# Even layer's pooling and convolution beside its input projection; the experts' gate multiplied into split rows

### What is the reference?

```python
def moe_swiglu(h, w_router, w_gate, w_up, w_down):
    logits = jnp.einsum('bsd,de->bse', h, w_router).astype(jnp.float32)
    top_v, top_i = lax.top_k(logits, TOP_K)
    wts = jax.nn.softmax(top_v, axis=-1)
    gates = jnp.sum(jax.nn.one_hot(top_i, N_EXPERTS, dtype=jnp.float32) * wts[..., None], axis=-2)
    ...
        a = jnp.einsum('sd,edf->sef', hb, w_gate)
        u = jnp.einsum('sd,edf->sef', hb, w_up)
        act = jax.nn.silu(a) * u * gb[:, :, None]
        return jnp.einsum('sef,efd->sd', act, w_down)
...
def causal_pool_mixer(u, pool_w, pool_scale):
    ...
    for gi, w in enumerate(POOL_WINDOWS):
        cg = csum[:, :, gi]
        shifted = jnp.pad(cg, ((0, 0), (w, 0), (0, 0)))[:, :S]
        cnt = jnp.minimum(t1, w).astype(jnp.float32)
        means.append((cg - shifted) / cnt[None, :, None])
    pooled = jnp.stack(means, axis=2).astype(u.dtype)
    y = jnp.einsum('bsgc,gcd->bsgd', pooled - ug, pool_w)
    return y.reshape(B, S, POOL_WIDTH) * pool_scale

def even_mixer(h, w_in, conv_w, pool_w, pool_scale, w_out):
    z = h @ w_in
    g_b, g_c, xa, xb = jnp.split(z, [SC_WIDTH, 2 * SC_WIDTH, 3 * SC_WIDTH], axis=-1)
    ya = g_b * causal_dwconv(g_c * xa, conv_w)
    yb = causal_pool_mixer(xb, pool_w, pool_scale)
    return jnp.concatenate([ya, yb], axis=-1) @ w_out
```

### What does the change do?

The even layer's input projection now makes its columns in the order pooling part, gate of the convolution's input, convolution's input, output gate. Pooling runs on VectorE after the first tile, its products on TensorE ahead of the third tile, their scaling on ScalarE and the convolution on VectorE in the fourth. The first two weight blocks of the output projection are split in the fourth tile, too. What is left behind the projection: multiplying the convolution by its gate, and the high parts (now on ScalarE) and low parts of the mixed rows, in four pieces that release the output projection one by one; its rows are taken in the order in which the pieces come. For the experts, the gate is applied to the expert's rows as a column (a row sum of the swapped gate matrix), the scaled rows are split into a high and a low part, and `combine` becomes a 0/1 matrix; the scatter is two rounded products in place of one fp32 product. The high buffers of some projections are reassigned.

```diff
--- before.py
+++ after.py
@@ -1875,11 +1875,56 @@
 POOL_WINDOWS = (2, 4, 8, 16)
 
 
-def even_dve(c, dve, st):
-    for sem, v in st['evacuated']:
-        dve.wait_ge(c.s[sem], v)
+class RowsFrom:
+
+
+    def __init__(self, view, first, k):
+        self.view, self.first, self.k = view, first, k
+
+    def __getitem__(self, at):
+        p, rows, cols = at
+        lo = (rows.start + self.first) % self.k
+        return self.view[p, lo:lo + rows.stop - rows.start, cols]
+
+
+def even_pool_dve(c, dve, p):
+
+    tile_evacuated(c, dve, p, 0)
+    for g, w in enumerate(POOL_WINDOWS):
+        x, cs, d = c.zT[:, 12 + g, :], c.work[:, 0:S], c.eq[:, 0:S]
+        c.vstep(dve.tensor_tensor_scan(cs, c.ones[:, 0:S], x, 0.0, ALU.mult, ALU.add))
+        c.vstep(dve.tensor_tensor(d[:, w:], cs[:, w:], cs[:, 0:S - w], ALU.subtract))
+        c.vstep(dve.tensor_tensor(d[:, 0:w], cs[:, 0:w], c.inv1[:, 0:w], ALU.mult))
+        c.vstep(dve.tensor_tensor(x[:, 0:w], d[:, 0:w], x[:, 0:w], ALU.subtract))
+        c.vstep(dve.scalar_tensor_tensor(x[:, w:], d[:, w:], 1.0 / w, x[:, w:], ALU.mult, ALU.subtract))
+        dve.sem_inc(c.s['ev_pooled'], 1)
+
+
+def even_pool_pe(c, pe):
+    for g in range(4):
+        pe.wait_ge(c.s['ev_pooled'], g + 1)
+        mm = pe.matmul(c.pb[g // 2][:, (g % 2) * S:(g % 2) * S + S], c.wpool[:, g, :], c.zT[:, 12 + g, :],
+                       start=True, stop=True)
+        if g % 2:
+            mm.then_inc(c.s['ev_product'], 1)
+
+
+def even_scale_act(c, act):
+
+    for g in range(4):
+        if g % 2 == 0:
+            act.wait_ge(c.s['ev_product'], g // 2 + 1)
+        sc = COL1['ev_pool_scale_2'] + g
+        act.activation(c.zT[:, 12 + g, :], c.pb[g // 2][:, (g % 2) * S:(g % 2) * S + S], ACT.Copy,
+                       scale=c.col1[:, sc:sc + 1]).then_inc(c.s['ev_scaled'], 1)
+
+
+def even_conv_dve(c, dve, p):
+
+    tile_evacuated(c, dve, p, 1)
+    tile_evacuated(c, dve, p, 2)
     flat = c.zT[:, :, :].rearrange('p m t -> p (m t)')
-    gb, gc, xa = flat[:, 0:4 * S], flat[:, 4 * S:8 * S], flat[:, 8 * S:12 * S]
+    gc, xa = flat[:, 4 * S:8 * S], flat[:, 8 * S:12 * S]
     c.vstep(dve.tensor_tensor(gc, gc, xa, ALU.mult))
     for m in range(4):
         u, y = c.zT[:, 4 + m, :], c.zT[:, 8 + m, :]
@@ -1887,39 +1932,54 @@
         c.vstep(dve.tensor_scalar(y, u, w[2], None, ALU.mult))
         for lag in (1, 2):
             c.vstep(dve.scalar_tensor_tensor(y[:, lag:], u[:, 0:S - lag], w[2 - lag], y[:, lag:], ALU.mult, ALU.add))
-    hi, lo = (b[:, 0:4, :].rearrange('p m t -> p (m t)') for b in (c.hT, c.hL))
-    c.vstep(dve.tensor_tensor(lo, gb, xa, ALU.mult))
-    c.vstep(dve.tensor_copy(r32(hi), lo))
-    c.vstep(dve.tensor_tensor(r32(lo), lo, high(hi), ALU.subtract))
-    for g, w in enumerate(POOL_WINDOWS):
-        x, cs, d = c.zT[:, 12 + g, :], c.work[:, 0:S], c.L[:, g * S:g * S + S]
-        c.vstep(dve.tensor_tensor_scan(cs, c.ones[:, 0:S], x, 0.0, ALU.mult, ALU.add))
-        c.vstep(dve.tensor_tensor(d[:, w:], cs[:, w:], cs[:, 0:S - w], ALU.subtract))
-        c.vstep(dve.tensor_tensor(d[:, 0:w], cs[:, 0:w], c.inv1[:, 0:w], ALU.mult))
-        c.vstep(dve.tensor_tensor(d[:, 0:w], d[:, 0:w], x[:, 0:w], ALU.subtract))
-        dve.scalar_tensor_tensor(d[:, w:], d[:, w:], 1.0 / w, x[:, w:], ALU.mult, ALU.subtract)\
-           .then_inc(c.s['ev_pooled'], 1)
-    for b in range(2):
-        dve.wait_ge(c.s['ev_product'], b + 1)
-        for g in (2 * b, 2 * b + 1):
-            sc = COL1['ev_pool_scale_2'] + g
-            c.vstep(dve.tensor_scalar(c.hL[:, 4 + g, :], c.pb[b][:, (g % 2) * S:(g % 2) * S + S], c.col1[:, sc:sc + 1],
-                                      None, ALU.mult))
-        hi, lo = (x[:, 4 + 2 * b:6 + 2 * b, :] for x in (c.hT, c.hL))
-        c.vstep(dve.tensor_copy(r32(hi), lo))
-        dve.tensor_tensor(r32(lo), lo, high(hi), ALU.subtract).then_inc(c.s['ev_mixT'], 1)
-
-
-def even_pe(c, pe, st):
-    for g in range(4):
-        pe.wait_ge(c.s['ev_pooled'], g + 1)
-        mm = pe.matmul(c.pb[g // 2][:, (g % 2) * S:(g % 2) * S + S], c.wpool[:, g, :], c.L[:, g * S:g * S + S],
-                       start=True, stop=True)
-        if g % 2:
-            mm.then_inc(c.s['ev_product'], 1)
-
-
-
+
+
+def even_fill(c, p, st):
+
+    def pe_pool(pe):
+        even_pool_pe(c, pe)
+
+    def act_last(act):
+        even_scale_act(c, act)
+        for i in range(2):
+            first_split(c, act, st['out'], i)
+
+    def dve_last(dve):
+        even_conv_dve(c, dve, p)
+        for i in range(2):
+            first_split(c, dve, st['out'], i)
+    return {('dve', 1): lambda dve: even_pool_dve(c, dve, p), ('pe', 2): pe_pool, ('act', 3): act_last,
+            ('dve', 3): dve_last}
+
+
+EV_PARTS = ((12, 0), (14, 2), (8, 4), (10, 6))
+
+
+def even_act(c, act, st):
+    act.wait_ge(c.s['proj_done'], 2 * st['last'] + 2)
+    act.wait_ge(c.s['ev_scaled'], 4)
+    for i, (at, to) in enumerate(EV_PARTS):
+        if i >= 2:
+            act.wait_ge(c.s['ev_gated'], i - 1)
+        act.activation(r32(c.hT[:, to:to + 2, :]), c.zT[:, at:at + 2, :], ACT.Copy).then_inc(c.s['ev_hi'], 1)
+
+
+def even_dve(c, dve, st):
+    for sem, v in st['evacuated']:
+        dve.wait_ge(c.s[sem], v)
+
+    def low(i):
+        at, to = EV_PARTS[i]
+        dve.wait_ge(c.s['ev_hi'], i + 1)
+        dve.tensor_tensor(r32(c.hL[:, to:to + 2, :]), c.zT[:, at:at + 2, :], high(c.hT[:, to:to + 2, :]), ALU.subtract)\
+           .then_inc(c.s['ev_mixT'], 1)
+    low(0)
+    low(1)
+    for m in (0, 2):
+        signal(dve, dve.tensor_tensor(c.zT[:, 8 + m:10 + m, :], c.zT[:, 8 + m:10 + m, :], c.zT[:, m:m + 2, :], ALU.mult),
+               c.s['ev_gated'], m // 2 + 1)
+    low(2)
+    low(3)
 
 
 def xa_stage(core, ready):
@@ -2355,7 +2415,7 @@
 
 
 MOE_COUNTS = dict(onehot=N_EXP, gathered=4 * N_EXP, hTa=4 * N_EXP, hTb=4 * N_EXP, hLe_sum=4 * N_EXP, sums=N_EXP, ye=N_EXP,
-                  swapped=N_EXP, combined=N_EXP, scat=NT * N_EXP) | {name: MOE_STEPS * N_EXP for name in
+                  swapped=N_EXP, gcol=N_EXP, ye_lo=N_EXP, combined=N_EXP, scat=NT * N_EXP) | {name: MOE_STEPS * N_EXP for name in
                                  ('gu', 'down', 'silu', 'act', 'T_hi', 'turned', 'actT')}
 
 
@@ -2536,12 +2596,13 @@
         mm.then_inc(E['down'], 1)
 
     def scatter(e):
-        pe.wait_ge(E['ye'], e + (1 + moe_before(p, 'ye')))
+        pe.wait_ge(E['ye_lo'], e + (1 + moe_before(p, 'ye_lo')))
         pe.wait_ge(E['combined'], e + (1 + moe_before(p, 'combined')))
         for n in range(NT):
             for h in range(2):
-                mm = pe.matmul(c.pb[2 * n + h][:, :], c.combine[:, n * P:n * P + P], c.ye[:, h * 512:h * 512 + 512],
-                               start=False, stop=True, skip_group_check=True)
+                for part in (c.ye, c.yeL):
+                    mm = pe.matmul(c.pb[2 * n + h][:, :], r32(c.combine[:, n * P:n * P + P]),
+                                   r32(part[:, h * 512:h * 512 + 512]), start=False, stop=True, skip_group_check=True)
             mm.then_inc(E['scat'], 1)
 
     def swap(e, before):
@@ -2676,12 +2737,14 @@
     def take_sum(e):
         act.wait_ge(E['down'], (e + 1) * MOE_STEPS + moe_before(p, 'down'))
         for h in range(2):
-            ins = act.activation(c.ye[:, h * 512:h * 512 + 512], c.pb[4 + h][:, :], ACT.Copy)
+            ins = act.activation(r32(c.ye[:, h * 512:h * 512 + 512]), c.pb[4 + h][:, :], ACT.Copy, scale=c.gcol[:, 0:1])
         ins.then_inc(E['ye'], 1)
+
     def take_more(e, half, g, last):
         if g == GATHERS:
             act.wait_ge(E['swapped'], e + (1 + moe_before(p, 'swapped')))
-            act.activation(c.combine[:, :], later_gather(c), ACT.Copy).then_inc(E['combined'], 1)
+            act.activation(c.work[:, :], later_gather(c), ACT.Copy, accum_out=c.gcol[:, 0:1]).then_inc(E['gcol'], 1)
+            act.wait_ge(E['gcol'], e + (1 + moe_before(p, 'gcol')))
         elif not last:
             take_gather(e + 1, 1 - half, g, later_gather(c))
     hi(0, 0, 0)
@@ -2747,8 +2810,21 @@
 
             dve.tensor_tensor(c.goh[:, :, :], c.onehot[half], c.gates[:, :, bass.ds(e, 1)].broadcast_to([P, NT, P]),
                               ALU.mult).then_inc(E['sums'], 1)
+        if g == GATHERS:
+            dve.wait_ge(E['gcol'], e + (1 + moe_before(p, 'gcol')))
+            dve.tensor_scalar(r32(c.combine[:, :]), later_gather(c), 0.0, None, ALU.is_gt).then_inc(E['combined'], 1)
+
+    def take_low(e):
+
+        dve.wait_ge(E['ye'], e + (1 + moe_before(p, 'ye')))
+        for h in range(2):
+            v = slice(h * 512, h * 512 + 512)
+            ins = dve.scalar_tensor_tensor(r32(c.yeL[:, v]), c.pb[4 + h][:, :], c.gcol[:, 0:1], high(c.ye[:, v]),
+                                           ALU.mult, ALU.subtract)
+        ins.then_inc(E['ye_lo'], 1)
 
     def next_one_hot(e, half, known):
+        take_low(e)
         if known is None:
             one_hot(e + 3, half)
     lo(0, 0, 0)
@@ -2766,7 +2842,7 @@
```

(34 more changed lines are left out.)

### What does the profiler show before the change?

The page is one execution under the profiler, slowest core; times in us unless marked ns, Lnnn a source line. Parts: engine busy times, 40 slices in busy tenths (PEclk is TensorE's granted clock), DMA queues, the critical chain, the costliest instruction groups (busy, mean ns, idle before and its releaser), DMA issues.

```text
span 2633.0 us, 30681 instructions
## 1 busy us (share of the span) xinstructions
PE 2290.3 (87%) x11133; PEld 1885.7 (72%) x11133; DVE 1855.3 (70%) x1946; ACT 1335.1 (51%) x1430; POOL 55.8 (2%) x130
## 2 busy tenths in 40 slices
PE   3836899784799999999999999997589999777998
PEld 3725788673677787878787878777477888666786
DVE  7877677677588887888798888875645546565454
ACT  2413333352357776777677777763244435344443
POOL 2000000000000000000000000000000000000000
PEclk9956999896799999999999999998799999898999
DMA  8740578550169998999999999994224554322453
GB/s 295 276 147 1 203 279 308 197 184 1 48 241 343 338 347 307 349 340 345 313 348 340 344 349 347 341 339 167 96 80 134 185 191 157 112 96 80 148 187 136
DMA packets 412855, 595.17 MB, mean 226 GB/s; under 512 B 20315, under 2 KB 327750, under 8 KB 412742
## 3 DMA queue, kind: packets, MB, share of 16 engines
q1 hardware_dynamic: 407040, 586.55, 64.4%
q10 hardware_dynamic: 5702, 7.04, 0.8%
HBM read 592.47 MB, written 1.05 MB: 225 GB/s over the span
## 4 chain that ended last, share of the span: by engine, by line
PE 69%; DVE 13%; DMA 6%; ACT 4%; issue 3%; SPq 1%; POOL 0%; DVEq 0%; ACTq 0%; POOLq 0%
PE bank L136 20%; PE bank L137 20%; PE bank L138 20%; DMA ring<-in_moe_w_up 4%; DVE ring_rounded L693 2%; DMA ring<-in_ffn_w_down 2%; PE bank L1738 1%; PE bank L2543 1%; PE bank L2503 1%; PE bank L2524 1%; DVE ada L907 1%; PE bank L1195 1%; DVE ring_rounded L291 1%; ACT PT_rounded L685 1%; ACT zT_rounded L685 1%
## 5 line engine op out<-in xcount | busy, mean ns | idle before, releaser
L136 PE MATMUL bank<-ring_rounded,hT_rounded 128*128 128x512 f32 (+3 forms) x944 | 375.3, 398 | 28.0 <-DVE ring_rounded L291 16.9
L693 DVE TENSOR_TENSOR ring_rounded<-ring,z_rounded 128x2048 fp32r<-128x2048 f32 x148 | 339.0, 2292 | 74.2 <-ACT z_rounded L685 71.9
L136 PE MATMUL bank<-ring_rounded,z_rounded 128*128 128x512 f32 x896 | 365.0, 407 | 11.9 <-issue 6.8
L693 DVE TENSOR_TENSOR ring_rounded<-ring,zT_rounded 128x2048 fp32r<-128x2048 f32 x145 | 332.3, 2292 | 53.0 <-ACT zT_rounded L685 52.1
L685 ACT ACTIVATE z_rounded<-ring 128x2048 fp32r<-128x2048 f32 x148 | 283.4, 1916 | 36.6 <-DMA ring<-in_moe_w_up 28.8
L685 ACT ACTIVATE zT_rounded<-ring 128x2048 fp32r<-128x2048 f32 x145 | 277.9, 1917 | 46.2 <-DMA ring<-in_moe_w_up 20.4
L136 PE MATMUL bank<-ring_rounded,L_rounded 128*128 128x512 f32 x712 | 285.7, 401 | 16.4 <-DVE ats_rounded L826 11.8
L137 PE MATMUL bank<-zT_rounded,ats_rounded 128*128 128x512 f32 x600 | 235.4, 392 | 0.0
L136 PEld LDWEIGHTS bank<-ring_rounded,hT_rounded 128*128 128x128 f32 x944 | 182.3, 193 | 65.3 <-issue 24.5
L136 PEld LDWEIGHTS bank<-ring_rounded,z_rounded 128*128 128x128 f32 x896 | 169.6, 189 | 53.8 <-issue 9.6
L138 PE MATMUL bank<-zT_rounded,L_rounded 128*128 128x512 f32 x488 | 191.8, 393 | 0.0
(11 more groups left out here) (488 smaller groups left out, 4881.2 us busy)
## 6 DMA issues: line engine op xcount, KB each, us to landing
ring<-in_moe_w_gate SPq DMA_DIRECT2D x224, 512.0 KB, 5.1
ring<-in_moe_w_up SPq DMA_DIRECT2D x224, 512.0 KB, 6.9
ring<-in_moe_w_down SPq DMA_DIRECT2D x224, 512.0 KB, 7.8
ring<-in_ffn_w_gate_up SPq DMA_DIRECT2D x88, 512.0 KB, 4.9
ring<-in_ffn_w_down SPq DMA_DIRECT2D x66, 512.0 KB, 7.7
ring<-in_w_ada SPq DMA_DIRECT2D x48, 512.0 KB, 7.1
ring<-in_w_in SPq DMA_DIRECT2D x32, 512.0 KB, 4.7
xn<-in_w_ada SPq DMA_DIRECT2D x24, 512.0 KB, 9.5
```

Source lines behind the costliest of these rows:

```text
L136: pe.matmul(out, r32(a[0]), r32(b[1]), start=start, stop=False, skip_group_check=True)
L693: dve.tensor_tensor(r32(w), w, high(hi), ALU.subtract).then_inc(sem_out, 1)
```

### How fast was the old version?

| | us |
|---|---|
| median of 3 runs | 2640.48 |
| lowest, highest | 2632.39, 2641.94 |
| the profiled execution, its own time | 2634.75 |
| its span in the profile | 2633.0 |

### Did it help?

The edit saved 1.0% of the run time.

| | us |
|---|---|
| changed kernel, median of 4 runs | 2610.6 (2603.3 to 2614.1) |
| kernel before, median of 4 runs | 2636.4 (2629.7 to 2641.9) |
| ratio, 95% interval | 0.990, 0.9878 to 0.9922 |
| span of the profiled execution | 2611.2 (before 2633.0) |

A forecast was written before the change was run, and what follows sets the result against it. VectorE was taken to bound the even layer's mixer, and loads (DMA engines 98% busy) mostly the experts. 2640.5 - 24 (even layer) - 3 (experts) = 2613.5 us; predicted 2613 us, range 2603 to 2625.

The forecast's parts named there:

- VectorE's idle time beside the input projection: Even layer: VectorE, idle most of each projection tile, takes nearly all the mixer's chain there; TensorE starts output 25 us earlier.
- the weight split held up by it: Input projection: pooling (about 7.8 us) delays VectorE's next weight split to about 1825 us, just before TensorE wants it at 1825.9.
- the pooling's products: Four products moved in front of tile 2 of the input projection, claimed to cost TensorE 2 us at full clock.
- The last copy: End of the input projection: VectorE's last copy (0.69 us), behind the convolution and two splits, slips to 1850.4 us.
- The forecast -24: Even layer's net: output projection 25 us earlier, pooling products costing 2 us, slow first output products returning about 1.
- A small term that missed: Start of the even output projection: its slow first matmuls, 0.43 us apart, were to return about 1 us.
- the rounded scatter: Experts: eight rounded products (1.8 us) replace an fp32 scatter (about 3.4 us), freeing 12 us over eight; counted as -3.
- The strongest way to the other side: Each expert's end: longer ACT-VectorE chain delays the next weight split, about 3 us eight times, giving 2641 us; no separate chance.

### Why was the prediction right in its sum, and wrong in one reason?

**The main cause.** The kernel became 25.8 us faster (2636.4 to 2610.6) because the gap in TensorE's work between the even layer's two projections fell from 27.4 us, with only four small pooling products in it, to 2.35 us. With the even layer's part of the change alone the kernel took 2607.2 us, a ratio of 0.9877 (0.9843 to 0.9911); with the experts' part alone 2633.5 us, a ratio of 0.9989 (0.9973 to 1.0005). The forecast was 27 us less, 24 of them in the even layer. From the end of the experts to the first output product it took 85.8 us before and 62.5 after, 23.3 less, and the same two numbers came out in the kernels with only one of the parts.

**The even layer, point by point.** The forecast was that VectorE's idle time beside the input projection holds the pooling and the convolution. It did, with less room than forecast in one place. Pooling was put at 7.8 us and took 8.4 (1816.45 to 1824.89), and the weight split held up by it, which was to be done just before TensorE needed it, ended at 1827.32 us, just after the last product of the tile before had started (1826.86). TensorE did not wait for it only because the pooling's products stand at that very place and held the next tile's first product to 1828.52. The convolution took 6.9 us in the fourth tile, against a forecast of 7.0. The last copy came 0.7 to 0.8 us late, since the two splits stood ahead of it, as forecast, and then one low part of 0.65 us let TensorE start, 2.35 us after its last product. The pooling's products cost 1.89 us inside the projection, against a forecast of 2. The forecast -24 measured -23.3. Of this the split ahead is 6.2 us: with the first two output weights split only behind the mixer, the first product waits 8.56 us.

**A small term that missed.** The output projection's slow first products were to give back about 1 us. They did not in the changed kernel: after a wait of 2.35 us instead of 7.34 the granted clock was again 0.52 for the first 3.4 us, which is the lower level (1.2 GHz), and the first eight products stood mostly 0.43 us apart. This term goes by the execution: behind the same wait the clock was 1.00 in the kernel with the even layer's part alone and in one whose TensorE loop over the experts was 20 instructions shorter, and 0.51 in one without the low part of the experts' rows. These are the windows of the first 3.4 us and of what follows:

```profile
1854.24:1857.64 3.40, 3.40 (x8) 2.73 (x9) 3.10 (x5) 2.21 (x3) 0.00 (x0) 0.52 0.58 225
1857.64:1862.00 4.36, 4.36 (x20) 3.57 (x19) 2.29 (x1) 1.25 (x2) 0.00 (x0) 1.00 0.00 0
```

**The experts: right size, wrong reason.** This is the step that failed, and that its size came out is luck. The forecast was that the rounded scatter frees 12 us of TensorE and that loads at 98% of the DMA engines' time let only 3 of them through. The stretch of the experts fell by 3.9 us (1059.2 to 1055.3), and TensorE's busy time by 13.0. But the loads were not what held it: with the low part of the experts' rows left out the same bytes came in 1026.1 us, 29.2 us sooner, at a DMA share of 1.00 and 345 GB/s. The share of 0.97 over a thousand microseconds in the kernel before had left over 30 us of idle DMA time. About half of it lies behind two stops of TensorE, where no load moved for 7.4 and 7.6 us (6.9 and 7.4 us in the changed kernel). What took the gain was, first, the return of TensorE's loop over a pair of experts: there it stood still for 3.07 and 3.34 us before and for 6.00 and 5.95 us after, 5.5 us more. All three kernels with the whole of the new experts' part and the long loop stood for 5.85 to 6.22 us there, both kernels with the experts unchanged for 3.07 to 3.66, so this goes with the experts' part. Second, the new low part of the rows puts VectorE between ScalarE and the scatter; at the last expert, where nothing hides it, TensorE waited 2.80 us for it where it had waited 1.17 us for ScalarE. These two are 7.2 of the 9.1 us by which busy time and stretch differ; where the other 2 lie was not found.

**What the loop's return is.** With one redundant wait of TensorE taken out of each down product, all work kept, the loop over a pair was 20 instructions shorter (about 1790 for 1810, counted in the compiled program), code loads fell from 78 to 60, both idle times vanished, and the kernel took 2590.7 us, 20 us less than the changed one (13.3 of them in the experts). The traces tie each stop to a load, too. In the changed kernel TensorE stood from 1013.86 to 1019.86 us, and one code load started in the window from 1016 to 1017 us:

```profile
q8 instruction: 1, 0.02, 6.7%
```

In the kernel before it stood from 1014.02 to 1017.09 us, and the load started in the window from 1013 to 1014 us:

```profile
q8 instruction: 1, 0.02, 6.8%
```

Such a load takes about 1.1 us, and TensorE went on 1.84 to 2.02 us after it had landed, at all twelve stops of the six kernels that have them. In these kernels a loop of about 1810 to 1842 instructions loaded its code again at each pass, nine blocks of it in the changed kernel; in the two kernels with a loop of about 1794 or 1790 it did not. This agrees with the Trainium skill, page "Runtime: NRT & Kernel Launch", section "Instruction fetch mechanics", in that a taken branch to code that is no longer held waits for a load, and in that a block is 16 KiB (0.98 MB in 60 packets here). The section gives 2048 instructions for TensorE's memory; here a loop of about 1810 did not stay held. One reading would fit both and was not tested: 2048 instructions are eight such blocks, and the loop's code lay in nine. Why the same loop length stood for 3 us before the change and 6 after it was settled only in part. The load that ended the stop started about when TensorE stopped before the change (0.03 us ahead of the first stop, 0.28 behind the second) and 2.9 us behind both stops after it; with the old fp32 scatter issued twice, a loop of about 1842 instructions, it started 1.8 and 1.0 us ahead of the stops, and they lasted 1.2 and 1.9 us. The less work TensorE had in the scatter, the longer it stood. What sets the moment at which the load starts stays open.

**The strongest way to the other side** was 3 us more at each of the experts' ends, 24 in all. The low part does cost something of that kind: with the code loading gone in both, the experts took 1042.0 us with the low part and 1026.1 without it, 15.9 us. But without the low part's products the rounded scatter frees 26.0 us of TensorE (1032.7 us busy before, 1006.7 in the kernel without the low part), which is more.

### What carries over to other kernels?

Look for a serial chain of a side engine between two large products, and price it by TensorE's one idle line there: all that depends on the first tiles alone goes beside the later tiles, ordered so that they are made first, and the weights of the next product are split ahead of the chain's end. A DMA share of 0.97 or 0.98 does not show that loads set the pace; look where the missing share lies, and what stood still there. In long unrolled loops read the code-load queue as well: an idle time put down to issue at a loop's return, and blocks of code loaded at every pass, say that the loop is a little too long, and a few redundant waits less can be worth more than an optimisation of the arithmetic.

### What did the runs show of the hardware that was not expected?

- 16 to 20 instructions of TensorE less in a loop of about 1810 took away 18 code loads and 12 us of idle time, and the loads of weights, which dried up for about 7 us behind each such stop, flowed on (340 GB/s from 1009 to 1030 us in the kernel with the shorter loop).
- The same wait of 2.34 or 2.35 us ahead of the same product was followed by 3.4 us at a granted clock of 0.52 in the changed kernel, and by a clock of 1.00 in the kernel with the even layer's part alone, whose window is below. This makes a difference of 1.5 us at one pause (eight products in 3.4 us in one, fifteen in the other) without any difference in the even layer's code. In both TensorE had been busy up to the wait.

```profile
1856.94:1860.34 3.40, 3.40 (x15) 2.84 (x16) 3.09 (x5) 2.22 (x3) 0.00 (x0) 1.00 0.58 219
```
